# New PSUM banks for every score task, projection group and output block, and scores four tasks in front of the values, in an 8-core hybrid decoder trunk

## The chip, the cores and the metric

The kernel runs on the 8 cores of one Trainium2 chip. Each core computes one of the 8 sequences of the batch, with all weights, and no core talks to another. The metric is the device time in microseconds of the slowest core. Lower is better.

## The reference, cut to what matters

Four layers; each normalises x, projects it to nine parts, runs two mixers beside each other, and adds a gated mixture of both back to x. The part that the change touches is the second mixer, dilated attention:

```python
D_MODEL, BATCH, SEQ, DEPTH, N_HEADS, HEAD_DIM = 1024, 8, 2048, 4, 16, 64
DILATED_PATTERNS = ((128, 1), (512, 4), (2048, 16))

for layer in range(DEPTH):
    h = rmsnorm(x, g_norm[layer])
    a_u, a_v, a_gate, q, k, v, b_gate, gate_logits = jnp.split(h @ w_in[layer], splits, axis=-1)
    y_a = chunked_spatial_gating(gelu(a_u), gelu(a_v), w_s[layer], b_s[layer], g_v[layer]) * silu(a_gate)
    y_b = dilated_attention(q, k, v) * silu(b_gate)
    g_a, g_b = split(sigmoid(gate_logits), 2, axis=-1)
    x = x + (g_a * (y_a @ w_proj_a[layer]) + g_b * (y_b @ w_proj_b[layer])) @ w_out[layer]
return rmsnorm(x, g_final)

def dilated_attention(q, k, v):      # per head: three patterns, mixed by their denominators
    # query t sees keys t - j*dilation, j = 0 .. window//dilation, score - slope*distance
    outs = [dilated_pattern(qh, kh, vh, slopes, w, d) for (w, d) in DILATED_PATTERNS]
    m_all = max of the row maxima
    alphas = [l * exp(m - m_all) for (_, m, l) in outs]
    o = sum(a * o for ...) / sum(alphas)
```

## The kernel before

Every engine has a program of its own, written out by hand; the order in it is the order of execution, and the engines meet at semaphores. TensorE's program is `tensor_program`, ScalarE's `scalar_program`, VectorE's `vector_program`; GpSimd issues the weight loads (4 slots of 512 KB, in the list of `weight_chunks`) and SyncE the other transfers.

A layer has stages, one after the other on TensorE: values of all heads (`v_rows`), then attention, then gates, merge, the gMLP branch, a second merge, and the output. Attention goes over the 8 head pairs `hp` (two heads of 64 rows, one in each half of the partitions). What follows is one head pair; these short names are used below:

- **S0 to S16**, `scores(t)`, TensorE: 17 score tasks, in four blocks b of 512 queries (S0-S2, S3-S6, S7-S11, S12-S16). A task is 6 to 16 small matmuls into a pair of PSUM banks, one bank for each head. Kinds: near (512 columns a head), start (256), middle (384), far (512).
- **E0 to E16**, `weights(t)`, ScalarE: the exponential of one task out of its two banks into one of six SBUF buffers, `PT[t % NPT]`. E(t) waits for S(t) and for V(t-6), which read that buffer last. Its end frees the banks.
- **K0 to K16**, `mask(t)`, VectorE: the distances' factor on that buffer.
- **V0 to V16**, `values(t)`, TensorE: probabilities by values, added up over a block in two PSUM banks ("o", one a head). V(t) waits for K(t).
- **N0 to N3**, `normalise(n)`, one for each block: on ScalarE the logarithms of both denominators and then one exponential into the single buffer `DD`, on VectorE two products that read the two o banks and free them. ScalarE's part waits for the block's last V and, since `DD` is one buffer, for VectorE's second product of the block before.
- **G0 to G7**, `next_group(hp + 1, g)`: eight projection groups (8 matmuls of 512 columns each) that make queries and keys of the next pair, or, in the last pair, the first gate groups. VectorE casts each out of its bank.
- **D0, D1**, `distances`: the factor tables of the next pair, ScalarE then VectorE.

The eight PSUM banks before: score tasks take banks 0-1 and 2-3 in turns, all groups G take bank 4, and the o banks of the blocks go round over 5, 6 and 7. `begin(key, *banks)` makes TensorE wait until the last user of these banks has been read out. TensorE's order, whose tasks of the next pair count on as S17, S18 ..., is S2 S3 (G0 before them), G1, S4 S5, V0 V1, G2, V2, S6 S7, G3, S8, V3 V4 V5, S9 S10, V6, G4, S11 S12, G5, V7 V8 V9, S13 S14, V10 V11, G6, S15 S16, G7, V12, S17 S18, V13 to V16. So two score tasks are in front of the values.

After attention the gate groups use four banks at a time: `next_banks()` starts with bank 0 in the first layer and with bank 4 in the three others.

Of the kernel before, what the change touches and what calls it, by code (L numbers as in the profile page):

```python
# [21 lines left out]
TASKS = 17  # L22
NPT = 6
FIRST = (0, 3, 7, 12)
TABLE = 576
SLOPES = [2.0 ** (-8.0 * (h + 1) / NH) for h in range(NH)]

# [188 lines left out]
def tensor_program(eng, m, ps, sem, v, n_chunks):  # L216
    state = dict(chunk=0)

    def begin(key, *banks):

        for need in sorted({v.last[b] for b in banks if v.last[b]}):
            eng.wait_ge(sem["evac"][need[0]], need[1])
        v.uses[banks[0]] += 1
        v.bank[key] = banks[0]
        v.evac[key] = v.uses[banks[0]]
        for b in banks:
            v.last[b] = (banks[0], v.uses[banks[0]])
# [68 lines left out]
    for l in range(NL):  # L296
# [20 lines left out]
            k = ("qk", l, hp, w, s)  # L317
            eng.wait_ge(sem["evac"][v.bank[k]], v.evac[k])

        def scores(t):  # L320
            if t >= 8 * TASKS:
                return
            hp, b, kind, a = task_of(t)
            bank = 2 * (t % 2)
            if kind == "near" and a == 0:
                projected(hp, 0, b)
                projected(hp, 1, b)
            begin(("s", l, t), bank, bank + 1)
# [22 lines left out]
        def values(t):  # L351
            if not 0 <= t < 8 * TASKS:
                return
            hp, b, kind, a = task_of(t)
            n = hp * 4 + b
            loads = 16 * (l * 8 + hp + 1)
            if kind == "near" and a == 0:
                eng.wait_ge(sem["vl0"][b], loads)
                for hh in range(2):
                    begin(("o", l, n, hh), 5 + (2 * n + hh) % 3)  # L360
            if kind in ("start", "middle") and a == 0:
                eng.wait_ge(sem["vl1"][b], loads)
            if kind == "far" and b == 2:
                eng.wait_ge(sem["vl2"], loads)
            eng.wait_ge(sem["masked"], l * 8 * TASKS + t + 1)
            for hh in range(2):
                block = ps[5 + (2 * n + hh) % 3]
                pt = m.PT[t % NPT][:, hh, :]
                if kind == "near":
                    for u, c, _, tile in near_pieces(b, a):  # L370
                        ins = product(n, hh, m.VL0[:, tile, :], pt[:, c:c + 128].rearrange("p (r m) -> p r m", r=16),
                                      near_queries(block, a + u))
                elif kind == "far":
                    for x in range(8):
                        ins = product(n, hh, m.VL2[:, x, :], pt[:, x * 64:x * 64 + 64].rearrange("p (e m) -> p e m", e=2),
                                      far_queries(block, x))
                else:
                    for r, c, w, _, tile in (middle_pieces(b, a) if b else start_pieces()):
                        ins = product(n, hh, m.VL1[:, tile, :], pt[:, c:c + w].rearrange("p (k m) -> p k m", k=4),
                                      middle_queries(block, r, w))  # L380
            end(("pv", l, t), ins)
            for hh in range(2):
                v.done["o", l, n, hh] = v.groups
            v.done["oall", l, hp] = v.groups
            v.done["block", l, n] = v.groups

        gate_w = []

        def next_gate(e):

            f2, s = e // 4, e % 4
            if e == 0:
                gate_w.append(acquire())
            project(("bg", l, f2, s), 4, gate_w[0], f2 * 128, s)
            if e == EARLY - 1:
                release()

        def next_group(hp, g):

            if hp == 8:  # L400
                next_gate(g)
                return
            qk(hp, g % 2, g // 2, 4)
            if g == 7 and hp % 2 == 1:
                release(2)

        scores(0)
        scores(1)
        for hp in range(8):
            t = hp * TASKS  # L410
            next_group(hp + 1, 0)
            scores(t + 2)
            scores(t + 3)
            next_group(hp + 1, 1)
            scores(t + 4)
            scores(t + 5)
            values(t)
            values(t + 1)
            next_group(hp + 1, 2)
            values(t + 2)  # L420
            scores(t + 6)
            scores(t + 7)
            next_group(hp + 1, 3)
            scores(t + 8)
            values(t + 3)
            values(t + 4)
            values(t + 5)
            scores(t + 9)
            scores(t + 10)
            values(t + 6)  # L430
            next_group(hp + 1, 4)
            scores(t + 11)
            scores(t + 12)
            next_group(hp + 1, 5)
            values(t + 7)
            values(t + 8)
            values(t + 9)
            scores(t + 13)
            scores(t + 14)
            values(t + 10)  # L440
            values(t + 11)
            next_group(hp + 1, 6)
            scores(t + 15)
            scores(t + 16)
            next_group(hp + 1, 7)
            values(t + 12)
            scores(t + 17)
            scores(t + 18)
            values(t + 13)
            values(t + 14)  # L450
            values(t + 15)
            values(t + 16)

# [31 lines left out]
        for hb in range(2):  # L485
            wv = [acquire(), acquire()]
            for i in range(16):
                bank = 4 + i % 4
# [104 lines left out]
def scalar_program(eng, m, ps, ps2, sem, v):  # L593
# [63 lines left out]
    for l in range(NL):  # L657
# [40 lines left out]
            eng.wait_ge(sem["vst"][i], v.vst_end[l, i])  # L698
        weights(0)
        weights(1)  # L700
        for hp in range(8):
            t, n = hp * TASKS, 4 * hp
            weights(t + 2)
            weights(t + 3)
            weights(t + 4)
            weights(t + 5)
            normalise(n)
            weights(t + 6)
            weights(t + 7)
            weights(t + 8)  # L710
            distances(hp + 1, 0)
            weights(t + 9)
            weights(t + 10)
            normalise(n + 1)
            weights(t + 11)
            weights(t + 12)
            distances(hp + 1, 1)
            weights(t + 13)
            weights(t + 14)
            normalise(n + 2)  # L720
            weights(t + 15)
            weights(t + 16)
            weights(t + 17)
            weights(t + 18)
            normalise(n + 3)

        for n in range(8):
            for s in range(4):
# [4 lines left out]
                else:  # L733
                    bank = result(("bg", l, n, s))
# [32 lines left out]
        for n in range(32):  # L767
# [6 lines left out]
            bank = result(key)  # L774
# [58 lines left out]
def vector_program(eng, m, ps, sem, v):  # L833
# [72 lines left out]
    for l in range(NL):  # L906
# [58 lines left out]
        distances(0, 0)  # L965
        distances(0, 1)
        mask(0)
        for hp in range(8):
            t, n = hp * TASKS, 4 * hp
            mask(t + 1)  # L970
            next_group(hp + 1, 0)
            normalise(n - 1, 0)
            mask(t + 2)
            normalise(n - 1, 1)
            mask(t + 3)
            next_group(hp + 1, 1)
            mask(t + 4)
            mask(t + 5)
            next_group(hp + 1, 2)
            normalise(n, 0)  # L980
            normalise(n, 1)
            mask(t + 6)
            next_group(hp + 1, 3)
            mask(t + 7)
            mask(t + 8)
            distances(hp + 1, 0)
            mask(t + 9)
            mask(t + 10)
            next_group(hp + 1, 4)
            normalise(n + 1, 0)  # L990
            normalise(n + 1, 1)
            mask(t + 11)
            mask(t + 12)
            next_group(hp + 1, 5)
            distances(hp + 1, 1)
            mask(t + 13)
            mask(t + 14)
            next_group(hp + 1, 6)
            normalise(n + 2, 0)
            normalise(n + 2, 1)  # L1000
            mask(t + 15)
            mask(t + 16)
            next_group(hp + 1, 7)
            mask(t + 17)
        normalise(31, 0)
        normalise(31, 1)

# [88 lines left out]
        for n in range(8):  # L1096
            for s in range(4):
# [5 lines left out]
                bank = result(p)  # L1103
# [235 lines left out]
```

## Time and profile before

| | us |
|---|---|
| three runs: lowest, median, highest | 3271.02, 3703.55, 3795.16 |
| the profiled execution | 3269.35 |
| span of its slowest core (cores 3258.2 to 3267.7) | 3267.7 |
| TensorE busy | 3153.7 (97%) |
| VectorE busy | 1717.6 (53%) |
| ScalarE busy | 1467.2 (45%) |
| attention, the four layers | 226.65, 227.39, 226.90, 226.89 |

The profile is of an execution that took 3269.35 us, 1.65 us more than its span; the three timed runs lie 1.7 us and 13% to 16% above it. TensorE is busy nearly throughout; the attention stages are 908 us of the span, and there the two other engines are busy four fifths of the time.

### The profile page before, as it was taken

Reading aid. Unit: us, or ns where it says so; the run is one execution under the profiler, and the core shown is the slowest. Engines: PE = TensorE matmul, PEld = TensorE weight load, DVE = VectorE, ACT = ScalarE, POOL = GpSimd, SP = SyncE. Lnnn points to the kernel's source line nnn. Section 1 sums busy time; section 2 is a strip of 40 time slices with the busy share of each in tenths; the row PEclk is TensorE's granted clock in tenths of the full one; section 3 lists DMA queues with packets and bytes.
Section 4 is the critical chain, followed back from the end, with each engine's and each line's share of the span. In section 5 each row is a group of like instructions: output and inputs, shape, how many; then the busy total and the mean of one; then the engine's idle time right before and its main releaser. Section 6 shows DMA issues by size and latency. Waiting matters only on the chain.

```text
span 3267.7 us, 67106 instructions; the slowest of 8 cores (3258.2 to 3267.7 us)
## 1 busy us (share of the span) xinstructions
PE 3153.7 (97%) x24608; PEld 1789.4 (55%) x24608; DVE 1717.6 (53%) x2781; ACT 1467.2 (45%) x2317; POOL 183.2 (6%) x214
## 2 busy tenths in 40 slices
PE   6999999999999999999999999999999999999998
PEld 4556447444756644744475554564447655465443
DVE  4578414643567722564357772256354776226635
ACT  3488416322268732632227872353132886244213
POOL 0000000000000000000100000000010000000000
PEclk9999999999999999999999999999999999999999
DMA  7644223324553432222454432233245443332225
GB/s 184 115 87 94 52 39 40 40 34 56 109 105 80 88 57 37 39 32 39 59 122 93 99 79 39 40 40 40 37 61 134 85 92 81 39 40 34 33 39 142
DMA packets 414540, 224.92 MB, mean 69 GB/s; under 512 B 174736, under 2 KB 404496, under 8 KB 414224
## 3 DMA queue, kind: packets, MB, share of 16 engines
q0 software_dynamic: 216608, 109.36, 26.5%
q1 hardware_dynamic: 197616, 111.26, 12.1%
q8 instruction: 208, 3.41, 0.4%
q14 instruction: 108, 0.88, 0.1%
HBM read 296.37 MB, written 33.55 MB: 101 GB/s over the span
## 4 chain that ended last, share of the span: by engine, by line
PE 86%; DVE 6%; issue 4%; ACT 3%; DMA 1%; ACTq 0%; DVEq 0%; POOL 0%; SPq 0%; POOLq 0%
PE ps L235 86%; ACT arena L595 3%; DVE arena L835 2%; DVE arena L911 2%; DVE arena L861 1%; DMA arena<-w_in 1%; DMA arena<-x 0%; DVE arena L914 0%; DVE arena L962 0%; ACTq L599 0%; DVEq L839 0%; POOL arena L1165 0%; ACTq L676 0%; DVEq L1281 0%; DVE arena L844 0%
## 5 line engine op out<-in xcount | busy, mean ns | idle before, releaser
L235 PE MATMUL ps<-arena 128*128 128x512 bf16 (+5 forms) x24608 | 3153.7, 293 | 101.8 <-ACT arena L595 48.9
L235 PEld LDWEIGHTS ps<-arena 128*128 128x128 bf16 (+1 forms) x24608 | 1789.4, 101 | 1465.8 <-issue 220.9
L595 ACT ACTIVATE arena<-ps 128x512 bf16<-128x512 f32 (+4 forms) x1600 | 1093.7, 705 | 1513.2 <-PE ps L235 1464.5
L835 DVE TENSOR_TENSOR arena<-ps,arena 128x512 bf16<-128x512 f32 (+2 forms) x768 | 518.6, 688 | 810.8 <-PE ps L235 711.4
L835 DVE TENSOR_TENSOR arena<-arena 128x1024 bf16<-128x1024 bf16 (+4 forms) x1000 | 575.3, 591 | 310.1 <-ACT arena L595 286.2
L595 ACT ACTIVATE arena<-arena 128x512 bf16<-128x512 f32 (+2 forms) x432 | 261.8, 628 | 170.9 <-DVE arena L835 126.6
L1165 POOL DMA_DIRECT2D arena<-w_in x144 | 126.1, 878 | 1987.2 <-PE ps L235 1986.2
L835 DVE TENSOR_TENSOR ps<-ps,arena 128x512 f32<-128x512 f32 x128 | 79.8, 692 | 129.4 <-PE ps L235 129.4
L911 DVE CAST arena<-ps 128x512 bf16<-128x512 f32 x128 | 88.3, 690 | 70.3 <-PE ps L235 70.3
L861 DVE SCALAR_TENSOR_TENSOR arena<-arena 128x512 bf16<-128x512 f32 (+1 forms) x160 | 108.0, 745 | 5.3 <-ACT arena L595 5.3
L879 DVE CAST arena<-ps 128x512 bf16<-128x512 f32 x64 | 43.9, 687 | 113.6 <-PE ps L235 110.0
L914 DVE CAST arena<-ps 128x512 bf16<-128x512 f32 x128 | 88.6, 692 | 25.9 <-PE ps L235 22.5
L1072 DVE SCALAR_TENSOR_TENSOR arena<-arena 128x512 bf16<-128x512 bf16 x128 | 88.6, 692 | 14.1 <-DVE arena L1067 0.9
L1067 DVE SCALAR_TENSOR_TENSOR arena<-arena,ps 128x512 bf16<-128x512 bf16 x128 | 87.1, 680 | 0.0
L777 ACT ACTIVATE arena<-arena 128x512 bf16<-128x512 f32 x128 | 80.6, 629 | 12.0 <-ACT arena L595 0.4
L595 ACT ACT_TABLE_LOAD x29 | 37.2, 1283 | 95.6 <-DVE arena L835 33.8
L1165 POOL DMA_DIRECT2D arena<-w_o x32 | 28.0, 876 | 300.4 <-PE ps L235 300.4
L844 DVE TENSOR_SCALAR arena<-ps 128x512 f32<-128x512 f32 x20 | 13.8, 691 | 49.9 <-PE ps L235 49.9
L1165 POOL DMA_DIRECT2D arena<-w_pa x16 | 14.0, 874 | 382.4 <-PE ps L235 382.4
L1165 POOL DMA_DIRECT2D arena<-w_pb x16 | 14.0, 873 | 367.0 <-PE ps L235 367.0
L1058 DVE TENSOR_SCALAR arena<-arena 128x1024 bf16<-128x1024 bf16 x64 | 25.7, 482 | 8.3 <-ACT arena L595 8.3
L962 DVE COPY arena<-ps 128x512 f32<-128x512 f32 x32 | 22.1, 692 | 7.5 <-PE ps L235 6.5
(11 smaller groups left out, 34.1 us busy)
## 6 DMA issues: line engine op xcount, KB each, us to landing
arena<-w_in POOLq DMA_DIRECT2D x144, 512.0 KB, 7.1
arena<-vd SPq DMA_DIRECT2D x256, 192.0 KB, 4.2
vd<-arena SPq DMA_DIRECT2D x128, 192.0 KB, 2.0
arena<-w_o POOLq DMA_DIRECT2D x32, 512.0 KB, 6.8
arena<-vd SPq DMA_DIRECT2D x32, 384.0 KB, 6.0
arena<-x SPq DMA_DIRECT2D x8, 1024.0 KB, 12.4
arena<-w_pb POOLq DMA_DIRECT2D x16, 512.0 KB, 5.9
arena<-w_pa POOLq DMA_DIRECT2D x16, 512.0 KB, 5.9
```

Of the source, the lines that this page charges most:

```text
L235: return eng.matmul(out, lhsT=lhsT, rhs=rhs, start=start, stop=stop, skip_group_check=True)
L595: return eng.activation(out=out, in_=in_, func=func, scale=scale)
L777: eng.activation(out=m.JUNK, in_=gg, func=AF.Square, scale=1.0, accum_out=m.SSQ[:, hb, i:i + 1]).then_inc(sem["ssq"], 1)
L835: return eng.tensor_tensor(out=out, in0=a, in1=b, op=op)
L861: eng.scalar_tensor_tensor(out=out, in0=x, scalar=g, in1=m.RSTD[s], op0=ALU.mult, op1=ALU.mult).then_inc(sem["ht"], 1)
L879: eng.tensor_copy(out=m.VST[n % 6].rearrange("p a (h c) -> p a h c", h=3)[:, :, 0:3:2, :], in_=ps[bank][:, :].rearrange("p (a h c) -> p a ...
L911: eng.tensor_copy(out=m.QT[hp % 2][:, s * 512:(s + 1) * 512].rearrange("p (r m) -> p r m", r=16), in_=ps[bank].rearrange("p (m r) -> p r m ...
L914: eng.tensor_copy(out=m.KT[hp % 2][:, s * 512:(s + 1) * 512], in_=ps[bank]).then_inc(sem["evac"][bank], 1)
L1058: eng.tensor_scalar(out=m.VN[:, :, c, :], in0=m.VN[:, :, c, :], scalar1=m.SSQ[:, 0, c:c + 1], scalar2=None, op0=ALU.mult).then_inc(sem["vn ...
L1067: eng.scalar_tensor_tensor(out=sg, in0=sg, scalar=1.0, in1=ps[bank][:, :], op0=ALU.add, op1=ALU.mult).then_inc(sem["evac"][bank], 1)
L1072: eng.scalar_tensor_tensor(out=uu, in0=uu, scalar=0.5, in1=sg, op0=ALU.mult, op1=ALU.mult).then_inc(sem["ug"], 1)
L1165: eng.dma_start(out=m.W[i % NSLOT], in_=w.rearrange("(kt p) f -> p kt f", p=128)).then_inc(sem["w"][i % NSLOT], 16)
```

## The change

`scores`, `next_gate` and `next_group` get the bank as an argument, and every call names it. The o banks come from a table by block. The order of the three programs is written anew: the first four score tasks of a pair come before its first group, S17 to S20 are issued in the pair before, the values of a block's tasks lie closer together, and G3 and G4 follow one on the other. `NPT` stays 6.

```diff
+OUT = (0, 6, 6, 4)
-        def scores(t):
+        def scores(t, bank):
-            bank = 2 * (t % 2)
-                    begin(("o", l, n, hh), 5 + (2 * n + hh) % 3)
+                    begin(("o", l, n, hh), OUT[b] + hh)
-            project(("bg", l, f2, s), 4, gate_w[0], f2 * 128, s)
+            project(("bg", l, f2, s), bank, gate_w[0], f2 * 128, s)
-        def next_group(hp, g):
+        def next_group(hp, g, bank):
-            qk(hp, g % 2, g // 2, 4)
+            qk(hp, g % 2, g // 2, bank)
-        scores(0)
-        scores(1)
+        scores(0, 2)
+        scores(1, 6)
+        scores(2, 2)
+        scores(3, 0)
         for hp in range(8):
             t = hp * TASKS
-            next_group(hp + 1, 0)
-            scores(t + 2)
+            next_group(hp + 1, 0, 2)
+            scores(t + 4, 6)
...
```

The new order of a head pair on TensorE, with the first bank in brackets (a score task and an o block take that bank and the next): G0 [2], S4 [6], S5 [0], G1 [3], S6 [6], S7 [4], V0 V1 V2 [0], G2 [2], V3 V4 V5 V6 [6], S8 [2], S9 [4], G3 [0], G4 [1], S10 [6], S11 [2], S12 [4], G5 [0], V7 [6], S13 [2], S14 [4], V8 to V11, G6 [0], S15 [2], S16 [4], G7 [1], S17 [2], S18 [6], V12 [4], V13 V14, S19 [2], S20 [0], V15 V16.

In the rows below, "waits evac6" is a wait for the reading out of bank 6, "waits masked" one for a K.

TensorE before, from G3 to the first values of block 1 (the rows are G3, S8, V3, V4 and the start of V5):

```order
L235 MATMUL ps<-arena 128x512 [waits evac4]
L235 MATMUL ps<-arena 128x512 x7
L235 MATMUL ps<-arena 128x128 [waits evac2]
L235 MATMUL ps<-arena 128x128 x7
L235 MATMUL ps<-arena 128x16x8 [waits vl01,evac6,evac7,masked]
L235 MATMUL ps<-arena 128x16x8 x7
L235 MATMUL ps<-arena 128x16x8 [waits masked]
L235 MATMUL ps<-arena 128x16x8 x7
L235 MATMUL ps<-arena 128x4x32 [waits vl11,masked]
```

TensorE in the change, S8, S9, G3, G4 and the start of S10, which stand behind V6:

```order
L236 MATMUL ps<-arena 128x128 [waits evac2,evac3]
L236 MATMUL ps<-arena 128x128 x7
L236 MATMUL ps<-arena 128x128 [waits evac4]
L236 MATMUL ps<-arena 128x128
L236 MATMUL ps<-arena 128x64 x2
L236 MATMUL ps<-arena 128x128 x2
L236 MATMUL ps<-arena 128x64 x2
L236 MATMUL ps<-arena 128x512 [waits evac0]
L236 MATMUL ps<-arena 128x512 x7
L236 MATMUL ps<-arena 128x512 [waits evac1]
L236 MATMUL ps<-arena 128x512 x7
L236 MATMUL ps<-arena 128x128 [waits evac6,evac7]
```

G3 no longer waits for the cast of G2 in bank 4 but for N0's first product (bank 0), G4 for N0's second, and S10 for both products of N1 (banks 6 and 7).

ScalarE before, from E5 through N0, E6, E7, E8, D0, E9, E10 to the start of N1:

```order
L595 ACTIVATE arena<-ps 128x2x384 [waits pe]
L595 ACTIVATE arena<-ps 64x512 [waits pe,evac7]
L595 ACTIVATE arena<-ps 64x512
L595 ACTIVATE arena<-arena 128x512 [waits lnd]
L595 ACTIVATE arena<-ps 128x2x384 [waits pe]
L595 ACTIVATE arena<-ps 128x1024 [waits pe] x2
L595 ACTIVATE arena<-arena 128x576 [waits mk]
L595 ACTIVATE arena<-ps 128x2x384 [waits pe] x2
L595 ACTIVATE arena<-ps 64x512 [waits pe,evac6]
```

ScalarE in the change, E5 and E6, E7, N0, D0, N1, E8, and E9:

```order
L598 ACTIVATE arena<-ps 128x2x384 [waits pe] x2
L598 ACTIVATE arena<-ps 128x1024 [waits pe]
L598 ACTIVATE arena<-ps 64x512 [waits pe,evac5]
L598 ACTIVATE arena<-ps 64x512
L598 ACTIVATE arena<-arena 128x512 [waits lnd]
L598 ACTIVATE arena<-arena 128x576 [waits mk]
L598 ACTIVATE arena<-ps 64x512 [waits pe,evac1]
L598 ACTIVATE arena<-ps 64x512
L598 ACTIVATE arena<-arena 128x512 [waits lnd]
L598 ACTIVATE arena<-ps 128x1024 [waits pe]
```

Five exponentials and D0 stood between N0 and N1; now D0 alone does, and E6 and E7 stand ahead of N0.

VectorE in the change, from the cast of G2 over N0's two products, D0, N1's first product, the cast of G3 and N1's second product to K8:

```order
L916 CAST arena<-ps 128x512 [waits pe]
L840 TENSOR_TENSOR arena<-ps,arena 64x512 [waits dd,pe] x2
L840 TENSOR_TENSOR arena<-arena 128x576 [waits mkx]
L840 TENSOR_TENSOR arena<-ps,arena 64x512 [waits dd,pe]
L919 CAST arena<-ps 128x512 [waits pe]
L840 TENSOR_TENSOR arena<-ps,arena 64x512 [waits dd,pe]
L840 TENSOR_TENSOR arena<-arena 128x1024 [waits evac2]
```

Before, K6, the cast of G3, K7, K8, D0, K9, K10 and the cast of G4 stood between the products of N0 and those of N1; now D0 alone does.

## Rows read from the trace of the kernel before

**Rows 1.** The page: its first line, and TensorE's line of part 5.

```profile
span 3267.7 us, 67106 instructions; the slowest of 8 cores (3258.2 to 3267.7 us)
...
L235 PE MATMUL ps<-arena 128*128 128x512 bf16 (+5 forms) x24608 | 3153.7, 293 | 101.8 <-ACT arena L595 48.9
```

**Rows 2.** Busy time by stretch: attention and the rest, layers 0, 1; one pair.

```profile
core 1: us, PE busy (x) PEld busy (x) DVE busy (x) ACT busy (x) POOL busy (x), PEclk, DMA share, GB/s
119.03:345.68 226.65, 213.90 (x2914) 135.47 (x2914) 177.40 (x279) 179.23 (x243) 7.86 (x9) 1.00 0.41 84
345.68:917.07 571.39, 569.11 (x3234) 310.60 (x3232) 245.95 (x407) 181.66 (x326) 37.57 (x43) 1.00 0.37 57
1144.46:1719.81 575.35, 570.95 (x3233) 310.97 (x3232) 245.96 (x407) 182.00 (x326) 37.56 (x43) 1.00 0.37 56
...
278.10:306.30 28.20, 26.71 (x364) 16.90 (x364) 22.24 (x36) 22.76 (x32) 0.00 (x0) 1.00 0.29 71
```

**Rows 3.** TensorE in order of time, one head pair of layer 0.

```profile
285.50 6.73 PE L235 MATMUL ps<-arena 128*128 128x512 bf16 x94 [0.15 <-DVE arena L911]
292.70 5.76 PE L235 MATMUL ps<-arena 128*128 128x512 bf16 x70 [0.47 <-DVE arena L911]
298.64 1.89 PE L235 MATMUL ps<-arena 128*128 128x512 bf16 x8 [0.19 <-DVE arena L911]
300.90 5.32 PE L235 MATMUL ps<-arena 64*128 64x128 bf16 x88 [0.37 <-ACT arena L595]
306.50 0.81 PE L235 MATMUL ps<-arena 128*128 128x512 bf16 x3 [0.29 <-DVE arena L911]
```

**Rows 4.** TensorE by short stretches of layer 1.

```profile
945.00:945.49 0.49, 0.49 (x16) 1.00 0.00 0
948.92:949.93 1.01, 0.54 (x18) 1.00 1.41 183
949.93:951.75 1.82, 1.82 (x9) 1.00 1.38 185
952.25:955.10 2.85, 2.85 (x34) 1.00 1.26 237
953.05:954.77 1.72, 1.72 (x11) 1.00 1.26 242
958.86:961.01 2.15, 2.15 (x49) 1.00 0.01 4
960.18:960.38 0.20, 0.20 (x10) 1.00 0.00 0
960.38:960.66 0.28, 0.28 (x17) 1.00 0.00 0
...
1148.31:1151.72 3.41, 3.41 (x10) 0.62 0.01 2
```

**Rows 5.** ScalarE in order of time, layer 1.

```profile
917.51 1.94 ACT L595 ACTIVATE arena<-ps 128x1024 bf16<-128x1024 f32 x2 [12.30 <-PE ps L235]
955.65 1.19 ACT L595 ACTIVATE arena<-ps 64x512 f32<-64x512 f32 x2 [1.63 <-PE ps L235]
971.20 1.70 ACT L595 ACTIVATE arena<-ps 128x768 bf16<-128x768 f32 x2
```

**Rows 6.** VectorE in order of time, layer 1.

```profile
917.24 0.69 DVE L914 CAST arena<-ps 128x512 bf16<-128x512 f32 x1 [1.03 <-PE ps L235]
955.04 0.69 DVE L911 CAST arena<-ps 128x512 bf16<-128x512 f32 x1 [0.35 <-PE ps L235]
957.74 1.41 DVE L835 TENSOR_TENSOR arena<-ps,arena 64x512 bf16<-64x512 f32 x2 [2.01 <-ACT arena L595]
1146.75 1.41 DVE L835 TENSOR_TENSOR arena<-ps,arena 64x512 bf16<-64x512 f32 x2 [2.65 <-ACT arena L595]
```

**Rows 7.** TensorE in order of time, start and end of attention in layer 1.

```profile
921.48 5.76 PE L235 MATMUL ps<-arena 128*128 128x512 bf16 x70 [1.49 <-DVE arena L911]
...
1148.31 11.99 PE L235 MATMUL ps<-arena 128*128 128x512 bf16 x47 [2.12 <-DVE arena L835]
```

More of the change, by code:

```diff
@@ L366, in values @@
             for hh in range(2):
-                block = ps[5 + (2 * n + hh) % 3]
+                block = ps[OUT[b] + hh]
                 pt = m.PT[t % NPT][:, hh, :]
@@ L387, in tensor_program, with next_gate @@
         gate_w = []
-        def next_gate(e):
+        def next_gate(e, bank):
             f2, s = e // 4, e % 4
@@ L393, in next_gate @@
                 gate_w.append(acquire())
-            project(("bg", l, f2, s), 4, gate_w[0], f2 * 128, s)
+            project(("bg", l, f2, s), bank, gate_w[0], f2 * 128, s)
             if e == EARLY - 1:
                 release()
-        def next_group(hp, g):
+        def next_group(hp, g, bank):
             if hp == 8:
-                next_gate(g)
+                next_gate(g, bank)
                 return
-            qk(hp, g % 2, g // 2, 4)
+            qk(hp, g % 2, g // 2, bank)
             if g == 7 and hp % 2 == 1:
                 release(2)
-        scores(0)
-        scores(1)
+        scores(0, 2)
+        scores(1, 6)
+        scores(2, 2)
+        scores(3, 0)
         for hp in range(8):
             t = hp * TASKS
-            next_group(hp + 1, 0)
-            scores(t + 2)
[L413 to L416, printed above, removed]
+            next_group(hp + 1, 0, 2)
+            scores(t + 4, 6)
+            scores(t + 5, 0)
+            next_group(hp + 1, 1, 3)
+            scores(t + 6, 6)
+            scores(t + 7, 4)
             values(t)
             values(t + 1)
-            next_group(hp + 1, 2)
             values(t + 2)
[L421 to L424, printed above, removed]
+            next_group(hp + 1, 2, 2)
             values(t + 3)
@@ L427, in tensor_program @@
             values(t + 5)
-            scores(t + 9)
-            scores(t + 10)
             values(t + 6)
[L431 to L434, printed above, removed]
+            scores(t + 8, 2)
+            scores(t + 9, 4)
+            next_group(hp + 1, 3, 0)
+            next_group(hp + 1, 4, 1)
+            scores(t + 10, 6)
+            scores(t + 11, 2)
+            scores(t + 12, 4)
+            next_group(hp + 1, 5, 0)
             values(t + 7)
+            scores(t + 13, 2)
+            scores(t + 14, 4)
             values(t + 8)
             values(t + 9)
-            scores(t + 13)
-            scores(t + 14)
             values(t + 10)
             values(t + 11)
[L442 to L445, printed above, removed]
+            next_group(hp + 1, 6, 0)
+            scores(t + 15, 2)
+            scores(t + 16, 4)
+            next_group(hp + 1, 7, 1)
+            scores(t + 17, 2)
+            scores(t + 18, 6)
             values(t + 12)
-            scores(t + 17)
-            scores(t + 18)
             values(t + 13)
             values(t + 14)
+            scores(t + 19, 2)
+            scores(t + 20, 0)
             values(t + 15)
@@ L700, in scalar_program @@
         weights(1)
+        weights(2)
+        weights(3)
         for hp in range(8):
             t, n = hp * TASKS, 4 * hp
-            weights(t + 2)
-            weights(t + 3)
             weights(t + 4)
             weights(t + 5)
-            normalise(n)
             weights(t + 6)
             weights(t + 7)
+            normalise(n)
+            distances(hp + 1, 0)
+            normalise(n + 1)
             weights(t + 8)
-            distances(hp + 1, 0)
             weights(t + 9)
             weights(t + 10)
-            normalise(n + 1)
             weights(t + 11)
             weights(t + 12)
-            distances(hp + 1, 1)
             weights(t + 13)
             weights(t + 14)
+            distances(hp + 1, 1)
             normalise(n + 2)
@@ L724, in scalar_program @@
             weights(t + 18)
+            weights(t + 19)
+            weights(t + 20)
             normalise(n + 3)
@@ L967, in vector_program @@
         mask(0)
+        mask(1)
+        mask(2)
         for hp in range(8):
             t, n = hp * TASKS, 4 * hp
-            mask(t + 1)
+            mask(t + 3)
             next_group(hp + 1, 0)
             normalise(n - 1, 0)
-            mask(t + 2)
             normalise(n - 1, 1)
-            mask(t + 3)
-            next_group(hp + 1, 1)
             mask(t + 4)
             mask(t + 5)
+            next_group(hp + 1, 1)
+            mask(t + 6)
+            mask(t + 7)
             next_group(hp + 1, 2)
@@ L981, in vector_program @@
             normalise(n, 1)
-            mask(t + 6)
+            distances(hp + 1, 0)
+            normalise(n + 1, 0)
             next_group(hp + 1, 3)
-            mask(t + 7)
+            normalise(n + 1, 1)
             mask(t + 8)
-            distances(hp + 1, 0)
             mask(t + 9)
+            next_group(hp + 1, 4)
             mask(t + 10)
-            next_group(hp + 1, 4)
-            normalise(n + 1, 0)
-            normalise(n + 1, 1)
             mask(t + 11)
+            next_group(hp + 1, 5)
             mask(t + 12)
-            next_group(hp + 1, 5)
-            distances(hp + 1, 1)
             mask(t + 13)
             mask(t + 14)
+            distances(hp + 1, 1)
             next_group(hp + 1, 6)
@@ L1004, in vector_program @@
             mask(t + 17)
+            mask(t + 18)
+            mask(t + 19)
         normalise(31, 0)
```

## The prediction, made before the changed kernel had run

> **What bounds the kernel now.** I read the stretches first, then TensorE's gaps inside one head pair, then the two other engines around each gap. TensorE is busy 3153.7 of 3267.7 us and idle 101.8 us in all [rows 1]. Attention is 226.65 us in the first layer, 213.90 busy; the rest of a layer is almost without gaps [rows 2]. So the change can only work inside 32 head pairs, at the start of attention and at its end.
>
> One pair is 28.20 us, with 26.71 busy on TensorE, 22.76 on ScalarE and 22.24 on VectorE [rows 2]. The idle 1.49 us is five waits: 0.47 us at G1, 0.19 at G3, 0.37 at S8, 0.28 at G5, 0.15 at G7 [rows 3]. Four are waits for a VectorE cast, since all groups share bank 4 and the cast queues between masks; the one at S8 is for ScalarE's exponential. A stall is a little larger than its gap, as the last matmul ahead of it is drawn longer: S2 and S3 with the wait behind them took 1.01 us, two such tasks without one 0.49, so 0.47 of idle time cost about 0.52 to 0.55 [rows 4]. I take 0.08 more for each of the five: 1.9 us of stall in a pair, 26.3 us of work. All five removed would be 61 us over 32 pairs.
>
> The Trainium skill (Perfetto Trace Analysis, Identifying the Most-Contended Engine) says that matmul busy time is no good measure of the distance to the best possible, because matmuls are pipelined. By that, the 97% of part 5 hides room; the trace agrees to the extent above, 1.9 us against 1.5 us.
>
> **What the change takes away.** G1 goes to bank 3, free since E2; G5, G6, G7 wait for casts of groups that are two or more tasks old; S8 waits for G2's cast, with four values tasks in between. Each of the old waits for a cast or for E6 is gone, 1.9 us a pair. The score tasks also stand in eight runs instead of nine. A run costs a switch on both sides: a group before a score task takes 1.82 us, before values 1.72; a score task takes 0.20 us before another, 0.28 before values [rows 4]. That is 0.17 us a pair less. Nothing is added to TensorE's work, and no transfer moves by more than a few microseconds.
>
> **What it adds: one long chain.** The o banks are now 0-1 and 6-7 for blocks 0 and 1, and G3, G4 and S10 stand right behind. S10 waits for both products of N1. Follow that back. N1's ScalarE part waits for N0's second product, because `DD` is one buffer; in the kernel before, N0's products were long done by then, here only D0 lies between. N0's ScalarE part stands behind E6 and E7, and these wait for V0 and V1 to give back one of six buffers, since the scores have run ahead to S7. So, from the start of V0:
>
> - V0 itself 0.3 us (two tasks and V2 are 2.85 - 1.72 us [rows 4], V0 is 6 of 22 matmuls), hand-over 0.55 us (V2 ended at 955.10, ScalarE began at 955.65 [rows 4, 5]): E6 starts at 0.85.
> - E6 and E7 together 1.7 us [rows 5]: 2.55.
> - N0: from ScalarE's start to VectorE's start 2.1 us (955.65 to 957.74 [rows 5, 6]), two products 1.4 us [rows 6]: 6.05.
> - Hand-over to ScalarE. The trace shows no such wait there; bounds are 0 and the 0.55 us above, and I take 0.15, near what it takes to go from the cast at 955.04 to 955.73 to G3 at 955.88: 6.2.
> - N1: 2.1 us again, first product 0.7, cast of G3 0.6 to 0.7, second product 0.7: 10.35. Back to TensorE 0.15: S10 can start at **10.5 us**.
>
> TensorE's work from V0 to S10: V0 V1 G2 V2 2.85 us; V3 to V6 with a score run between 2.15, less that run 0.48 (0.20 and 0.28), 1.67; S8 and S9 with the switches 0.5 to 0.6; G3 1.72; G4 1.82 [rows 4]. That is **8.6 us**, or 8.5 as V2 no longer stands before a score task. So 2.0 us of stall appear, some 0.4 at G3 (N0's first product comes at 0.85 + 1.7 + 2.1 + 0.7 + 0.15 = 5.5, and 5.1 us of work precede) and 1.6 at S10. The rest of the pair is 26.3 - 0.17 - 8.5 = 17.6 us. There I find one more wait, at S7 [bank 4], for N3 of the pair before, whose ScalarE part follows E17 to E20. Counted from S17's end: ScalarE starts E17 0.3 us later, two such exponentials take 1.94 us [rows 5], E19 0.6 and E20 1.0, so N3 starts at 3.8 and S7 may start 2.1 + 1.4 + 0.15 later, at 7.45. TensorE is there at 7.3 (S18, V12 to V16 and the scores between 2.9 us, then G0, S4, S5, G1, S6 with their switches 4.4). That is 0.15 us more, and 32 us for each microsecond that anything in it slips.
>
> The new pair: 10.5 + 17.6 + 0.1 = 28.2 us against 28.20. **Over 32 pairs: 0 us.** The chain's parts are uncertain by 0.5 us either way, so 16 us.
>
> **The start of attention.** Eight groups fill the eight banks, S0 follows. Before, S1 finds its bank free, and G1 waits 1.49 us for G0's cast behind the first tables and masks, 1.0 more than in a later pair [rows 7]. Now S1 takes banks 6-7, whose cast ends at 917.93 [rows 6]: 0.8 us of wait. S2 then needs E0 (from 917.51, 1.0 us), 0.3 us. G0 needs E2, which follows E1; E1 can start 0.3 us after S1, at about 918.6, and E1 and E2 are 1.6 us: 920.3, 1.2 us later than TensorE comes there. Together 2.3 us against 1.0. **Four layers: +5 us**; between 0 and 10.
>
> **The end of attention.** In layers 1 to 3 the gate groups begin with bank 4. Before, block 3's o banks were 7 and 5: one group ran in bank 4, then TensorE was idle 2.12 us until N3's second product had freed bank 5 [rows 7], and the next stretch was granted half the clock: 3.41 us for one group, mean 0.62, against 1.72 us [rows 4]. Now block 3 has banks 4 and 5, so the first group waits for the first product. That ends at 1147.45 (the two last from 1146.75 and take 1.41 [rows 6]), TensorE starts at 1147.6 and has two groups to do, one at half clock as before: 3.4 + 1.7 end at 1152.7. Before, the second of the two ended at 1151.7. **Three layers: +3 us.** In layer 0 the gates start with bank 0 and nothing changes; the rest of that layer is 571.39 us against 575.35 [rows 2], which is the price of that exit.
>
> **The sum:** 0 + 5 + 3 = +8 us on the profiled execution's 3269.35: **3277 us**. That execution agrees with the lowest of the three runs (3271.02); the median 3703.55 is of executions of the same program that took 13% longer for reasons that this change does not touch, so I state the time for one like the profiled one. What a measurement of this kernel can tell from no change is about 2%, 65 us.
>
> **Rivals.**
> 1. *The banks do free TensorE.* If N0 and N1 came 2 us earlier (E6 and E7 not held by V0 and V1, or a shorter chain), the stalls would go and not come back: 32 x 2.07 = 66 us less, plus 8, **3211 us**. With half of it **3240**. For it: every old wait is a wait for a bank. Against it: the single `DD` and the six buffers, which the order of the program shows. The Trainium skill (Perfetto Trace Analysis, Matmuls) wants independent groups to rotate through the banks so that reading out overlaps with the next group, and by that rule this case would hold; rows 3 agree that one bank for all groups costs waits.
> 2. *Slower: N3 holds S7, and V0 starts late.* Four exponentials and N3 stand in ScalarE's queue in a row, E4 and E5 behind them, and S7 and V0 wait for both. No slack is left. If E17 to E20 run later by 0.5 to 1.5 us, that is added to each pair, as the chain from V0 begins later: +16 to +48 us, **3293 to 3325 us**. It decides from the first tenth of a slip on. For it: the sum above has S7 late already; against it: ScalarE is idle 5 us of a pair.
> 3. *The clock falls inside attention.* The steady waits there are under 0.5 us [rows 3], and over all of attention in layer 0, its start with a wait like the 1.49 us of rows 7 included, the granted clock is 1.00 [rows 2]; after 2.12 us idle it fell. The new stall at S10 is 1.6 us in each pair. A stretch at half clock costs 1.7 us [rows 4]: in every pair +54 us, **3331 us**. The Trainium skill (TensorE: Matmul & The Clock Gate, A second HAM failure mode) reports a kernel in which cycling through PSUM banks made TensorE idle for short times often enough for its clock to swing; by that rule this rival holds, while the trace, with five waits a pair and full clock, so far speaks against it.
>
> **Chances.** Forecast with its own bounds, 3259 to 3295: 0.62. Part of the stalls gone, 3232 to 3259: 0.13; nearly all, under 3232: 0.05. Rival 2 and milder clock trouble, 3295 to 3335: 0.16; above: 0.04. The range 3242 to 3305 leaves out two in ten. Faster by over 2% (under 3204) 0.02, slower by over 2% (over 3335) 0.04, within 0.94.
>
> **What would show it.** Right: the period of a pair stays near 28.2 us; the waits at G1, G5, G7 are gone, and a wait of about 1.5 us for a VectorE product stands ahead of S10, a smaller one ahead of G3; G0 of the first pair starts about 3.2 us after S0; 2.9 to 3.2 us idle at the exits of layers 1 to 3. Wrong: a period of 27 us, or waits ahead of S7 and V0, or a granted clock under 1 in attention.

## The result and the profile after

The changed kernel takes 3277.7 us (median of 8 executions), the kernel before 3268.7 on the same chip (median of 7), a ratio of 1.0026 [1.0015, 1.0037]. That is 9 us or a quarter of a per cent more: inside the 2% named in the prediction, and small but measurable with this many executions. The profiled execution took 3278.56 us against 3269.35. Executions in which one die ran at a lower clock, such as the 3703.55 and 3795.16 of the times before, are left out here and in all comparisons below (with them the medians of 11 executions are 3278.32 and 3269.04).

The page of the changed kernel, its first line and TensorE's line of part 5, and TensorE's own list of waits (in total, how many, the longest), which answer to [rows 1]:

```profile
span 3277.0 us, 67262 instructions; the slowest of 8 cores (3267.3 to 3277.0 us)
L236 PE MATMUL ps<-arena 128*128 128x512 bf16 (+5 forms) x24608 | 3150.8, 293 | 114.0 <-DVE arena L840 62.3
PE ps L236 <- DVE arena L840: 62.3, 70, 3.1
PE ps L236 <- ACT arena L598: 41.7, 42, 16.0
...
PE ps L236 <- DVE arena L919: 2.7, 4, 0.7
```

Idle time is 114.0 us where it was 101.8, and its owner has changed: ScalarE's exponentials led before, now VectorE's products do (L840, formerly L835), with 62.3 us in 70 waits, some two a pair. Of the many small waits for casts four are left.

Next the stretches, whose columns are those of [rows 2]. "The rest" of a layer is all that follows attention up to the next layer's S0, and "the exit" is its first gate groups. The rows are attention and the rest in layers 0 and 1, the way from S0 to G0 in layer 1, G0 itself, one head pair, and in the last pair of layer 1 the 3.65 us from S10 on, then the start of the exit:

```profile
119.61:346.24 226.63, 211.89 (x2914) 135.33 (x2914) 178.47 (x279) 179.01 (x243) 7.87 (x9) 1.00 0.42 84
346.24:917.62 571.38, 569.09 (x3232) 310.69 (x3230) 245.99 (x407) 181.68 (x326) 37.58 (x43) 1.00 0.37 56
917.62:1148.29 230.67, 215.27 (x2913) 136.28 (x2912) 178.46 (x279) 178.87 (x243) 7.87 (x9) 0.99 0.42 86
1148.29:1722.96 574.67, 569.26 (x3232) 310.78 (x3233) 245.98 (x407) 181.99 (x326) 37.57 (x43) 1.00 0.37 56
917.62:920.79 3.17, 1.47 (x32) 0.95 (x31) 2.82 (x5) 2.68 (x4) 0.00 (x0) 1.00 0.97 258
920.79:924.26 3.47, 3.47 (x8) 1.02 (x8) 1.53 (x3) 0.77 (x1) 0.00 (x0) 0.51 0.55 147
952.75:980.74 27.99, 25.67 (x352) 16.44 (x348) 22.10 (x35) 21.98 (x31) 0.00 (x0) 1.00 0.47 95
1134.55:1138.20 3.65, 3.65 (x39) 1.96 (x40) 2.90 (x5) 2.64 (x3) 0.00 (x0) 0.67 0.00 0
1151.41:1154.60 3.19, 3.19 (x15) 1.47 (x16) 1.01 (x2) 2.52 (x4) 0.00 (x0) 1.00 0.17 22
```

A pair is 27.99 us against 28.20, and layer 0's attention is 226.63 against 226.65: it gained nothing. Layer 1's is 230.67 where the four stages before had 226.65 to 227.39, and its granted clock is under 1. The four attention stages sum to 915.4 us (226.63, 230.67, 229.21, 228.85) against 907.8, so 7.5 of the 9.3 us by which the span grew are there. The rests of the layers add 1.2 (571.38, 574.67, 576.19, 519.79 against 571.39, 575.35, 575.36, 518.74), the part ahead of attention 0.6.

TensorE in order of time, the start of attention, then the last pair and the exit of layer 1, which answer to [rows 3] and [rows 7]:

```profile
918.64 0.40 PE L236 MATMUL ps<-arena 64*128 64x128 bf16 x8 [0.67 <-DVE arena L919]
919.24 0.84 PE L236 MATMUL ps<-arena 64*128 64x64 bf16 x16 [0.20 <-ACT arena L598]
920.79 11.32 PE L236 MATMUL ps<-arena 128*128 128x512 bf16 x126 [0.71 <-ACT arena L598]
932.39 3.61 PE L236 MATMUL ps<-arena 128*128 128x512 bf16 x16 [0.28 <-DVE arena L840]
937.31 0.90 PE L236 MATMUL ps<-arena 64*128 64x128 bf16 x25 [1.30 <-DVE arena L840]
...
1129.36 3.61 PE L236 MATMUL ps<-arena 128*128 128x512 bf16 x16 [0.28 <-DVE arena L840]
1134.55 13.74 PE L236 MATMUL ps<-arena 64*128 64x128 bf16 x192 [1.57 <-DVE arena L840]
1151.41 10.95 PE L236 MATMUL ps<-arena 128*128 128x512 bf16 x50 [3.12 <-DVE arena L840]
```

From G0 on (920.79, in one row up to V6 and S9) only two waits are left in a pair: 0.28 us at G3 and 1.30 at S10. The exit waits 3.12 us. G0 at the start of this layer took 3.47 us at clock 0.51, twice its 1.7 to 1.8. In nearly all pairs S10 waits 1.30 us; it is 1.49 us in the second pair of layer 0, 1.57 in the last pair of layer 1 and 1.58 in the seventh of layer 2.

The two other engines around these waits, ScalarE first, then VectorE:

```profile
927.73 2.94 ACT L598 ACTIVATE arena<-ps 128x768 bf16<-128x768 f32 x4 [1.24 <-PE ps L236]
930.76 1.21 ACT L598 ACTIVATE arena<-arena 128x512 f32<-128x512 f32 x2
933.07 1.20 ACT L598 ACTIVATE arena<-ps 64x512 f32<-64x512 f32 x2 [1.10 <-DVE arena L840]
...
931.56 1.41 DVE L840 TENSOR_TENSOR arena<-ps,arena 64x512 bf16<-64x512 f32 x2 [0.72 <-ACT arena L598]
...
935.15 0.68 DVE L840 TENSOR_TENSOR arena<-ps,arena 64x512 bf16<-64x512 f32 x1 [1.39 <-ACT arena L598]
935.76 0.67 DVE L919 CAST arena<-ps 128x512 bf16<-128x512 f32 x1
936.47 0.69 DVE L840 TENSOR_TENSOR arena<-ps,arena 64x512 bf16<-64x512 f32 x1
```

This is the chain of the prediction. E6, E7 and N0's two logarithms start at 927.73 (the four instructions), N0's products at 931.56, and N1's logarithms only at 933.07, after ScalarE had been idle for 1.10 us for the product that gives back the single `DD`. N1's products end at 937.16, S10 starts at 937.31.

### The profile page after: what moved, and what is told of

It is laid out like the page before. It is cut to its first block, busy times and chain, and to the rows that moved or that the text cites. A ratio compares the mean times of both kernels' runs of the same rounds, so it can differ in the third digit from the quotient of the medians.

```text
span 3277.0 us, 67262 instructions; the slowest of 8 cores (3267.3 to 3277.0 us)
## 1 busy us (share of the span) xinstructions
PE 3150.8 (96%) x24608; PEld 1791.5 (55%) x24608; DVE 1721.4 (53%) x2781; ACT 1466.6 (45%) x2317; POOL 183.2 (6%) x214
## 3 DMA queue, kind: packets, MB, share of 16 engines
q8 instruction: 208, 3.41, 0.4%
## 4 chain that ended last, share of the span: by engine, by line
PE 86%; ACT 5%; issue 4%; DVE 3%; DMA 2%; DVEq 0%; ACTq 0%; POOL 0%; SPq 0%; POOLq 0%
PE ps L236 86%; ACT arena L598 5%; DVE arena L840 2%; DVE arena L866 1%; DMA arena<-w_in 1%; DMA arena<-x 0%; DVE arena L919 0%; DVE arena L916 0%; DVEq L844 0%; POOL arena L1172 0%; ACTq L602 0%; DVEq L952 0%; ACTq L695 0%; DVE arena L967 0%; DVEq L1288 0%
## 5 line engine op out<-in xcount | busy, mean ns | idle before, releaser
L236 PE MATMUL ps<-arena 128*128 128x512 bf16 (+5 forms) x24608 | 3150.8, 293 | 114.0 <-DVE arena L840 62.3
L840 DVE TENSOR_TENSOR arena<-ps,arena 128x512 bf16<-128x512 f32 (+2 forms) x768 | 518.8, 688 | 804.8 <-PE ps L236 716.8
L840 DVE TENSOR_TENSOR arena<-arena 128x1024 bf16<-128x1024 bf16 (+4 forms) x1000 | 581.4, 592 | 335.0 <-ACT arena L598 308.7
L840 DVE TENSOR_TENSOR ps<-ps,arena 128x512 f32<-128x512 f32 x128 | 79.8, 692 | 129.5 <-PE ps L236 129.5
```

What stands on the lines that cost most here:

```text
L236: return eng.matmul(out, lhsT=lhsT, rhs=rhs, start=start, stop=stop, skip_group_check=True)
L840: return eng.tensor_tensor(out=out, in0=a, in1=b, op=op)
```

## The experiments

Each is an edit of the changed kernel unless its name begins with x_before. The ratio is to the kernel before, run on the same chip beside it.

### Two DD buffers (x_dd2)

```diff
-        self.DD = self.at(t + 12288, [512], F32)
+        self.DD = [self.at(o, [512], F32) for o in (t + 12288, r + 37888, t + 14336)]
...
+def dd_of(n):
+    return 0 if n % 2 == 0 else 1 if n < 28 else 2
...
-            if n:
-                k = ("o", l, n - 1, 1)
+            if n > 1:
+                k = ("o", l, n - 2, 1)
```

The buffers take turns from block to block; the third address stands in for the second one in the last pair of a layer.

> The changed kernel with two DD buffers in turns, so that N1's ScalarE part no longer waits for N0's second product. Theory of the chain (V0, E6, E7, N0, N1, S10, tied by the single DD): N1 follows D0 at once, 1.0 us earlier, so the idle time ahead of S10 falls from 1.30 to about 0.3 us, a head pair from 28.0 to 27.0 us, the kernel by 32 x 1.0 us to about 3246 us. Rival (ScalarE's queue or the six PT buffers hold S10, not DD): 1.30 us stays and the time stays at 3278.

Measured: 3241.55 to 3243.98 us, ratio 0.9919 [0.9899, 0.9938]. TensorE in layer 1, and one pair of it:

```profile
923.03 3.61 PE L241 MATMUL ps<-arena 128*128 128x512 bf16 x16 [0.28 <-DVE arena L846]
926.87 5.31 PE L241 MATMUL ps<-arena 64*128 64x128 bf16 x95 [0.23 <-DVE arena L846]
...
1053.89:1080.80 26.91, 26.40 (x370) 16.89 (x367) 22.39 (x36) 22.68 (x32) 0.00 (x0) 1.00 0.45 111
```

S10's wait fell from 1.30 to 0.23, G3's stayed, and the pair from 27.99 to 26.91. With nothing else touched, over 1 us a pair, 36 us in all: the wait of N1 for N0's second product was what held S10 for 1.07 of its 1.30 us.

### A seventh probability buffer for pairs 0 to 6 (x_npt7)

```diff
-        self.PT = [self.at(t + i * 2048, [2, 512], BF16) for i in range(NPT)]
+        self.PT = [self.at(t + i * 2048, [2, 512], BF16) for i in range(NPT)] + [self.at(r + 37888, [2, 512], BF16)]
...
+def pt_of(t):
+    return t % 7 if t < 7 * TASKS else (t - 7 * TASKS) % NPT
```

> The changed kernel with a seventh PT buffer in the first seven head pairs of a layer (the last pair has six). E6 then waits for V16 of the pair before and E7 for V0, so N0 can start 0.65 us earlier. Theory of the chain: the 0.28 us ahead of G3 go and the 1.30 ahead of S10 become about 0.9; 28 pairs x 0.65 = 18 us less, about 3260 us. Rival (N0 is not held by E6 and E7; the six buffers cost nothing): unchanged at 3278.

Measured: 3255.5 to 3261.7 us, ratio 0.9969 [0.9954, 0.9984].

```profile
1057.80:1085.15 27.35, 26.36 (x370) 16.89 (x367) 22.38 (x36) 22.66 (x32) 0.00 (x0) 1.00 0.53 120
```

G3's wait is gone, S10's is about 1.0, the pair 27.35. In the eighth pair, which keeps six buffers, the waits are 0.29 and 1.30, as in nearly all pairs of the changed kernel: a control inside the same execution. The buffers hold the head of the chain (E6 behind V0), by 0.6 us a pair.

### E7 behind N0 (x_late7)

```diff
             weights(t + 6)
-            weights(t + 7)
             normalise(n)
+            weights(t + 7)
```

and `mask(t + 7)` behind N0's products on VectorE in the same way.

> The changed kernel with E7 behind N0 on ScalarE instead of ahead of it, and K7 behind N0's products on VectorE. Theory of the chain (N0 stands behind E6 and E7, which wait for V0 and V1): N0 starts 0.9 us earlier, the 0.28 us ahead of G3 go and the 1.30 ahead of S10 fall to about 0.7; 28 us less, about 3250 us. Rival (N0 is bound by V2 or the queue gives the time back at S9, which waits for E7): no more than 5 us.

Measured: 3250.7 to 3253.7 us, ratio 0.9949 [0.9936, 0.9962]. G3 waits no more, S10 0.80 us in most pairs.

```profile
1006.11:1033.36 27.25, 26.42 (x371) 16.91 (x367) 22.38 (x36) 22.66 (x32) 0.00 (x0) 1.00 0.45 111
```

So the order in ScalarE's queue is a third handle on the same chain, without any memory: 0.74 us a pair.

### The first pair's banks and order (x_start)

```diff
-        scores(1, 6)
-        scores(2, 2)
-        scores(3, 0)
+        scores(1, 4)
+        scores(2, 0)
...
+            f = hp == 0
+            next_group(hp + 1, 0, 6 if f else 2)
+            if f:
+                scores(3, 4)
...
```

The first pair's S0 to S2 take banks that are free early, and G0 stands ahead of S3.

> The changed kernel with other banks and one other place in the first head pair of each layer only: S0 in 2-3, S1 in 4-5, S2 in 0-1, then G0 in bank 6, S3 behind it. The four waits at the start of attention (0.67, 0.20, 0.12 and 0.71 us idle) should go, some 2 us a layer with their tails, 8 us. If the half-clock stretch that follows them in layers 1, 2 and on some cores 3 comes from these waits, it goes too and takes 1.7 us each with it: about 3265 us. Rival (the half-clock stretch has another cause): about 3270 us, with the stretch still at the start.

Measured: 3263.9 to 3268.3 us, ratio 0.9987 [0.9976, 0.9998]. TensorE in layer 1, where attention begins at 919.39:

```profile
916.71 8.43 PE L236 MATMUL ps<-arena 128*128 128x512 bf16 x90
925.42 2.90 PE L236 MATMUL ps<-arena 128*128 128x128 bf16 x30 [0.28 <-issue]
929.49 5.80 PE L236 MATMUL ps<-arena 128*128 128x128 bf16 x64 [1.17 <-DVE arena L918]
935.68 2.49 PE L236 MATMUL ps<-arena 64*128 64x128 bf16 x38 [0.39 <-DVE arena L842]
```

No core has a stretch at half clock at the start of any layer, while in the changed kernel 15 of the 32 starts (8 cores, 4 layers) had one, and every core at least one. So the waits at the start, or the order around them, brought these stretches. The 1.17 us that V3 now waits (for the cast of G2) are mostly taken from S10, which waits 0.39 there instead of 1.30: the chain ends when it ends. Stretches at half clock inside attention remained, on three cores at 1129 to 1131 us, which is S10 of the last pair of layer 1, where its wait is 1.58 and not 1.30.

### The exit: bank 0 first for the gates (x_exit, x_before_exit)

```diff
+        bankset[0] = 0
         for j in range(1, 4):
             w = acquire()
```

> The changed kernel with the gate groups behind attention beginning with bank 0 in every layer, as they do in layer 0, where no o bank is in the way. The 3.1 us idle at the exits of layers 1 to 3 should go, and the half-clock stretch behind it (1.7 us) with it: the rest of a layer 571.4 us instead of 574.7 to 576.6, together some 12 us, about 3266 us. Rival (the clock falls there for another reason, the idle time inside attention for one): the stretch stays, about 3270 us.

Measured: 3259.2 to 3267.5 us, ratio 0.9975 [0.9953, 0.9997]. TensorE around the exit of layer 1, and the rest of that layer:

```profile
1145.84 14.52 PE L236 MATMUL ps<-arena 64*128 64x128 bf16 x125
...
1150.60:1722.30 571.70, 569.41 (x3234) 310.74 (x3230) 245.89 (x407) 181.71 (x326) 37.57 (x43) 1.00 0.38 56
```

No wait is left at the exit, and no half clock; the rest of layers 1 to 3 is 571.7, 571.7 and 516.2 us. The same line put into the kernel before:

> The kernel before with one edit: the bank counter is set back to zero ahead of the late gates in every layer. If the exit wait of the kernel before and the half-clock stretch behind it come from the gates' bank order alone, as they did in the changed kernel (rest of a layer 574.7 to 571.7 us), then the rest of layers 1 to 3 takes 571.4 to 572 us in place of 575.4 and the time falls by 9 to 12 us, to about 3258 us, ratio 0.997. Rival: in the kernel before the wait at the exit stands for the last products of the normalisation and not for a bank, so another bank order only moves it, and the half clock stays: 3266 to 3270 us, rest of a layer at 574 to 575. Attention stages stay at 226.7 to 227.4 us in either case.

Measured: 3256.72 and 3258.63 us, 10 to 12 us under the kernel before; from two executions no interval is given. Its rests in layers 1 to 3 are 571.4, 571.4 and 515.4 us, and none of its cores has a half-clock stretch from 107 us to the last 14 us of the run. VectorE's last products wait for ScalarE as long as before (2.66 us, 2.65 in [rows 6]), while TensorE runs straight through:

```profile
1134.83 15.39 PE L235 MATMUL ps<-arena 128*128 128x128 bf16 x163
...
1145.39 1.41 DVE L836 TENSOR_TENSOR arena<-ps,arena 64x512 bf16<-64x512 f32 x2 [2.66 <-ACT arena L596]
```

So the bank order at the exit cost both kernels 3 to 4.5 us in each of layers 1 to 3. It is a remedy that needs nothing of the change.

### The new order with the old banks (x_oldbanks)

```diff
-                    begin(("o", l, n, hh), OUT[b] + hh)
+                    begin(("o", l, n, hh), 5 + (2 * n + hh) % 3)
...
-            qk(hp, g % 2, g // 2, bank)
+            qk(hp, g % 2, g // 2, 4)
```

and `bank = 2 * (t % 2)` for the scores, as before the change.

> The order of the change with the banks of the kernel before: score tasks in 0-1 and 2-3 in turns, all groups in bank 4, o banks round over 5, 6, 7. Theory: the order alone puts V3 behind N0 (bank 5 twice), G4 behind G3's cast, S10 behind E8, which stands behind N1; about 1 us more a pair than the change, some 3308 us. Rival (the new banks are what costs, since they put G3, G4 and S10 behind N0 and N1): the waits of the change go, 3260 us or less.

Measured: 3429.8 to 3435.1 us, ratio 1.0499 [1.0481, 1.0517], far over the 3308 that was expected. TensorE in one pair of layer 1, and three pairs:

```profile
993.33 3.55 PE L236 MATMUL ps<-arena 64*128 64x128 bf16 x56 [0.42 <-ACT arena L599]
997.31 5.25 PE L236 MATMUL ps<-arena 128*128 128x512 bf16 x54 [0.44 <-DVE arena L917]
1005.66 5.34 PE L236 MATMUL ps<-arena 128*128 128x128 bf16 x56 [3.09 <-DVE arena L841]
1012.39 2.69 PE L236 MATMUL ps<-arena 128*128 128x512 bf16 x32 [1.39 <-DVE arena L920]
1015.68 7.41 PE L236 MATMUL ps<-arena 64*128 64x128 bf16 x112 [0.61 <-ACT arena L599]
...
968.26:1000.67 32.41, 26.94 (x370) 16.83 (x367) 22.53 (x35) 22.62 (x32) 1.75 (x2) 1.00 0.37 45
1000.67:1034.99 34.32, 28.22 (x371) 18.11 (x368) 22.53 (x35) 23.18 (x32) 0.00 (x0) 0.95 0.49 96
1034.99:1068.81 33.82, 28.39 (x371) 18.22 (x367) 22.54 (x35) 22.90 (x32) 1.76 (x2) 0.95 0.34 52
```

In the first pair block 0's o banks are 5 and 6 there and block 1's 7 and 5; later pairs shift the numbers, but block 1's second bank is always block 0's first. So V3 waits for N0's first product, 2.46 us in most pairs (3.09 in the one shown). The prediction's own chain has the size: the product comes 5.5 us after V0, and 2.85 of work precede V3. G4 behind G3 in one bank waits for its cast, 0.94 to 1.4 us in all pairs but the last, and S10 waits 0.61 us for E8. The expectation had named all three, but put them at about 1 us a pair more than the change. Then the clock comes on top: a pair without a half-clock stretch is 32.41 us, the two shown with one are 34.32 and 33.82, and most pairs of a layer have one. So the new order needs its banks: without them it costs 5%. The new banks under the old order were not run.

### All remedies together (x_best, x_best2)

x_best has two `DD`, the seventh buffer, the first pair of x_start, the exit, and N1's second product ahead of the cast of G3:

```diff
-            next_group(hp + 1, 3)
             normalise(n + 1, 1)
+            next_group(hp + 1, 3)
```

> All cures together on the changed kernel: two DD buffers, seven PT buffers, N1's second product ahead of G3's cast, the first pair's start and the exit from bank 0. The waits ahead of G3 and S10 should be gone, a pair 26.4 us or a little less (26.9 with two DD buffers had 0.5 us idle left): 32 x 1.6 = 51 us, start 12, exit 12: about 3204 us, 2% below the kernel before. Rival (ScalarE's queue, N3 ahead of S7 and V0, takes over as the next bound): a new wait at S7 or V0 of 0.3 us and more a pair, 3215 us or above.

Measured: 3204.9 to 3209.7 us, ratio **0.9812 [0.9799, 0.9826]**. One pair, attention of layer 1, and TensorE's waits over the whole span:

```profile
941.86:968.14 26.28, 26.28 (x370) 16.84 (x367) 22.11 (x36) 22.58 (x32) 0.00 (x0) 1.00 0.45 110
907.08:1120.29 213.21, 210.84 (x2914) 134.90 (x2914) 176.86 (x279) 179.02 (x243) 7.87 (x9) 1.00 0.45 92
...
PE ps L251 <- ACT arena L616: 39.1, 34, 15.9
PE ps L251 <- issue: 4.8, 8, 2.3
PE ps L251 <- DVE arena L935: 4.6, 4, 1.2
PE ps L251 <- DVE arena L859: 3.5, 8, 0.7
```

TensorE does not wait in that pair at all; waits for products fell from 62.3 to 3.5 us. Against the changed kernel's profiled execution, attention is 57.9 us shorter (857.5), the rests 12.5. It beats both kernels, and the kernel before with the exit mended by some 50 us. Whether a second `DD` or a seventh buffer would also help the old order was not run, so these 50 us are not shown to be due to the new order alone.

x_best2 takes x_late7's order in place of the seventh buffer:

> As x_best, but with six PT buffers and E7 behind N0. The chain is as short as with seven buffers (N0 starts 0.9 us earlier instead of 0.65), so the time should be the same within 5 us, about 3204. Rival (six buffers hold more than E6 and E7): waits at V3 or S9, 3215 us or more.

Measured: 3206.01 and 3209.08 us. On core 4 of its profiled execution attention takes 212.7 to 212.8 us in layers 1 to 3, against 213.2, 212.8 and 214.8 on x_best's slowest core. So without the buffer it comes within a few microseconds of x_best; finer than that these executions don't tell.

## Why the prediction came out as it did

The forecast of 3277 us stands beside the profiled execution's 3278.56, and the range held. That is not the same as a right prediction. Of its three terms, 0, 5 and 3, each missed something, and one cost, the half clock inside attention, was not in the sum. The total came near by luck: the pairs came out 6 us under their term, the clock some 7 us over. One of the prediction's own signs of being wrong, a granted clock under 1 in attention, came true in three of the four layers (0.99).

- **The old waits go: right.** None of the five is left [rows 3]. V0 waits only now and then, 0.2 us at most on the slowest core.
- **The chain takes their place: right, and shown.** 0.28 us at G3 and 1.30 at S10, where 0.4 and 1.6 were forecast. From V0 (927.12) to S10 (937.31) it is 10.19 us, not 10.5: ScalarE began E6 0.6 us after V0, not 0.85, and the hand-over from N0's second product to N1 was 0.10, not 0.15. Each link was moved alone: the single `DD` 1.08 us a pair, the sixth buffer 0.64, E7 ahead of N0 0.74.
- **The pair at 28.2 us: mis-sized.** It is 28.0, so the term is -6 us over 32 pairs and not 0. The chain was 0.3 us shorter than its sum, and S7 never waited for N3.
- **The start at +5 us: the waits right, the clock wrong.** S0 to G0 was to take 3.2 us and took 3.17. But the sum took the clock there as unchanged, and the only ground for it was that the start before, with its single wait of 1.49 us, had kept full speed. After 0.67, 0.20, 0.12 and 0.71 us of waits within 3.2 us, G0 ran at half clock (3.47 us at 0.51), 1.7 us more [rows 4]. That is the step that failed. x_start, which takes these waits away, has no such stretch on any core and runs 13 us faster, the waits themselves included. In layer 0 of the slowest core the stretch did not come, and there the start's cost and the pairs' gain cancel: 226.63 against 226.65.
- **Rival 3, the clock inside attention: partly what happened.** It was priced as a stretch in each pair, 54 us; "milder clock trouble" had a chance but no price. The slowest core had four stretches in its four attention stages, against none before: at the starts of layers 1, 2 and 3 (921, 1726 and 2532 us) and at S10 of the last pair of layer 1 (1136). At 1.7 us each they are 7 us, most of the 9, and they fall where the time does: attention grew by 0.0, 3.3, 2.3 and 2.0 us in the four layers, with 0, 2, 1 and 1 stretches. All 8 cores together had 21 of them in attention (15 at starts, 5 at that S10, 1 in the fourth pair of layer 0), where the kernel before had none, and the mean span of the cores grew by 8 us, from 3263 to 3271. The Trainium skill (TensorE: Matmul & The Clock Gate, A second HAM failure mode) describes such swings for a kernel that cycles through PSUM banks; the trace agrees in kind: one of 32 pairs here, and in x_oldbanks, with over 5 us idle a pair, most of them.
- **The exit at +3 us: too high.** The rests of layers 1 to 3 sum to 1670.7 us against 1669.5, +1.2. The wait rose from 2.12 to 3.12 us as forecast, and layers 2 and 3 grew by 0.8 and 1.05 us, near the 1 us forecast for each. In layer 1 the half clock came in the last pair instead and the exit had none (1.00 over 1151.41:1154.60), so that rest was even 0.7 us shorter (574.67). One reading was off without harm: the 3.41 us of [rows 4] hold ten matmuls, a group of eight and two more, and not "one group"; that a stretch costs 1.7 us stands, as G0 shows.
- **Rival 1, the banks free TensorE: refuted for this change, confirmed as a possibility.** Its condition was a shorter chain, and x_best meets it: a pair is 26.28 us, 61 us less over 32 pairs where the rival had 66. That the totals are so near (3207 and 3211) is in part chance, as x_best also mends the start and the exit, which the rival counted at +8.
- **Rival 2, N3 holds S7:** no core's steady pair shows that wait.

The sum for the slowest core: pairs -6 and starts +5 (only their difference is seen in a stage; the -6 is worked out from the steady pair, the +5 is the forecast, which S0 to G0 bears out), half clock +7, exits +1, the part before attention +0.6: +7.6 of 9.3. What remains is single longer waits, such as pairs of 28.3 to 29.0 us. x_start, at 3264 to 3268 us, puts the starts with their half clock at some 13 us.

## What to carry to other kernels

When banks are handed out anew, follow the whole chain that frees them, through every engine's queue and every single-buffered intermediate: here the banks were free for the taking and a 2 KB buffer, `DD`, decided 1 us of each pair. A new order pays in full only with the buffers of all its links: against the kernel before, the second `DD` alone gave 0.8%, each other remedy less, all together 1.9%. And price new waits with the clock. Here some, not all, of the waits of 1.5 us and more, and of the clusters of shorter ones, cost a stretch at half speed on top, 1.7 us each.

## What the runs showed of the hardware

- A stretch at half clock inside the layers was 3.41 us long in nearly all cases and 6.83 in the others, and costs about 1.7 us for 3.41.
- The length of a wait alone did not decide it. Inside the pairs of the changed kernel, S10's 1.30 us was followed by no stretch in any pair of the slowest core. S10 waits 1.58 us (1.57 on the slowest core) on all eight cores in the last pair of layer 1, where a stretch followed on five, and again in the seventh pair of layer 2, where none followed. x_oldbanks' 2.46 us was followed by one in most pairs. The 1.49 us at the start of the kernel before [rows 7] was followed by none on any core.
- Waits that are short one by one came ahead of one too: 0.67, 0.20, 0.12 and 0.71 us within 3.2 us at the start of layer 1. The same four waits at the start of layer 0 on core 5 were followed by full speed. What decides between the two is open.
- In layer 0, S8 of the fourth pair waits 1.47 us in the changed kernel and 2.28 in x_best for nothing that the profile shows ("issue"); on one core of the changed kernel and three of x_best a half-clock stretch begins there (217, and 212 or 213 us). The cause is open, no run was made for it.
